# Routing on the unnormalised residual: the inverse root moves behind the router, the output projection goes by token tile

## The diff under test

The router and the gather now read `x3`, the residual without its norm. The transposes of `x3` are copied without modulation; the gain is folded into the router's weights (`wg_router`) and the shift becomes a row of 16 numbers (`shift_row`) from eight matmuls ahead of the projection. The inverse root is applied where the router's result is read, and in the selection matrix that gathers the tokens. The projection goes by token tile, with the first tile's transposes ahead of the last product and the router split in two halves by tile. Both spreads run in one place, behind the transposes `hT` of the mLSTM branch. An exponential on a constant is put ahead of the softmax's.

```diff
@@ order of units
     u.add("adacol2", 4)
-    u.add("bc2", 2, "AV")
     u.add("cols", 1)
...
     u.add("hT", 2)
+    u.add("bc2", 2, "AV")
+    u.add("bc5", 2, "AV")
...
-    u.add("out1", 4)
-
-    u.add("h2T", 4, "AV")
+    u.add("shiftrow", 1)
+    u.add("out1", 3)
+    u.add("h2T.0", 2, "A")
+    u.add("out1.last", 1)
+    u.add("h2T.1", 2, "A")
     u.add("route", 1)
-    u.add("bc5", 2, "AV")
     u.add("affT", 1)
@@ sync (weight loads)
-            sp.wait_ge(s["unit_done"], U.at("out1", 1) + 1)
+            sp.wait_ge(s["unit_done"], U.at("out1", 2) + 1)
             expert_load(0, 5)
-            sp.wait_ge(s["unit_done"], U.at("out1", 3) + 1)
+            sp.wait_ge(s["unit_done"], U.at("out1.last") + 1)
             expert_load(0, 6)
-            wait_emptied(sp, "out1")
             expert_load(0, 7)
@@ scalar
             merge_gates("merge0", 2, 8)
+            for name, dst in (("bc2", bc2), ("bc5", bc5)):
+                give(A.copy(dst[:, 0:512], take(name, 0)[:]))
...
+            for t in range(2):
+                for i in range(2):
+                    give(A.copy(hT3[:, 4 * i:4 * i + 4, t * P:(t + 1) * P],
+                                take(f"h2T.{t}", i)[:].rearrange("p (k t) -> p k t", k=4)))
             root(3, sm[:, 8:10], sm[:, 4:6])
-            modulate("h2T", hT3, 16, 0, 24)
+            A.activation(cst[:, 3:4], cst[:, 1:2], ACT.Exp)
             act.wait_ge(s["soft_arg"], 1)
             A.activation(affn.rearrange("p t e -> p (t e)"), affn.rearrange("p t e -> p (t e)"), ACT.Exp).then_inc(s["aff_exp"], 1)
-            give(A.copy(bc5[:, 0:512], take("bc5", 0)[:]))
@@ vector
             gains(16, 0, 32, C_NFFN)
-            wait_emptied(dve, "kcn")
-            give(V.tensor_copy(bc2[:, 512:1024], take("bc2", 1)[:]))
+            make_diag(5, diag5, s["bc_diag"])
             b = take("cols")
...
+            for name, dst in (("bc2", bc2), ("bc5", bc5)):
+                give(V.tensor_copy(dst[:, 512:1024], take(name, 1)[:]))
+            dve.wait_ge(s["unit_done"], U.at("bc5", 1) + 1)
             for o in range(2):
                 b = take(f"uT{o}", 1)
...
+            dve.wait_ge(s["moe_landed"], 64)
+            link(tt(wg_router, w_router, gcol[:, 16:24].unsqueeze(2).broadcast_to([P, KD, 16])))
+            dve.sem_inc(s["router_scaled"], 1)
+            give(V.tensor_copy(shift_row, take("shiftrow")[:, 0:16]))
...
             rms(3)
+
+            b = take("route")
             for t in range(2):
-                ins = V.tensor_scalar(xn2[:, t], x3[:, t], sm[:, 12 + t:13 + t], None, ALU.mult)
-            ins.then_inc(s["xn2_ready"], 1)
-            modulate("h2T", hT3, 16, 0, 24)
-            make_diag(5, diag5, s["bc_diag"])
-            dve.wait_ge(s["moe_landed"], 64)
-            b = take("route")
-            lg = b[:, 0:32].rearrange("p (t e) -> p t e", t=2)
-            link(V.tensor_reduce(sm[:, 24:26], lg, AX.X, ALU.max))
-            link(tt(affn, lg, sm[:, 24:26].unsqueeze(2).broadcast_to([P, 2, 16]), ALU.subtract))
+                ins = stt(affn[:, t], b[:, t * 16:(t + 1) * 16], sm[:, 12 + t:13 + t], shift_row, ALU.mult, ALU.add)
+            link(ins)
+            dve.sem_inc(s["freed_dve"], 1)
+            link(V.tensor_reduce(sm[:, 24:26], affn, AX.X, ALU.max))
+            link(tt(affn, affn, sm[:, 24:26].unsqueeze(2).broadcast_to([P, 2, 16]), ALU.subtract))
             dve.sem_inc(s["soft_arg"], 1)
-            dve.sem_inc(s["freed_dve"], 1)
-            give(V.tensor_copy(bc5[:, 512:1024], take("bc5", 1)[:]))
             dve.wait_ge(s["aff_exp"], 1)
...
-                tt(sel, iota.unsqueeze(1).broadcast_to([P, 2, CAP]), rank[:, 0].unsqueeze(2).broadcast_to([P, 2, CAP]),
-                   ALU.is_equal).then_inc(s["sel_ready"], 1)
+                for t in range(2):
+                    ins = V.tensor_scalar(sel[:, t], iota, rank[:, 0, t:t + 1], sm[:, 12 + t:13 + t], ALU.is_equal, ALU.mult)
+                ins.then_inc(s["sel_ready"], 1)
@@ tensor
             ada_turn(2)
-            pe.wait_ge(s["bc_diag"], 1)
-            spread("bc2", diag)
...
+            for i, (name, dg) in enumerate((("bc2", diag), ("bc5", diag5))):
+                pe.wait_ge(s["bc_diag"], i + 1)
+                spread(name, dg)
             pe.wait_ge(s["conv_done"], 12)
...
-            for n in range(2):
-                arrived(pe, S_OUT + n)
-                for t in range(2):
-                    gemm_N("out1", 2 * n + t, slot(S_OUT + n, 8, 512), 512, merged, t, KD, s["merged_ready"] if n + t == 0 else None)
-            pe.wait_ge(s["xn2_ready"], 1)
-            for i in range(4):
-                b = open_unit("h2T", i)
-                for j in range(2):
-                    for t in range(2):
-                        ins = tr(b[:, j * T + t * P:j * T + t * P + P], xn2[:, t, 2 * i + j:D:8])
-                close(ins)
+            def turn_out(t):
+                wait_emptied(pe, "out1" if t == 0 else "out1.last", 2 if t == 0 else 1)
+                for i in range(2):
+                    b = open_unit(f"h2T.{t}", i)
+                    for j in range(4):
+                        ins = tr(b[:, j * P:(j + 1) * P], x3[:, t, 4 * i + j:D:8])
+                    close(ins)
+            def route(b, t):
+                for q in range(KD):
+                    if q % 4 == 0:
+                        wait_emptied(pe, f"h2T.{t}", q // 4 + 1)
+                    ins = mm(b[:, t * 16:(t + 1) * 16], hT3[:, q, t * P:(t + 1) * P], wg_router[:, q], q == 0, q == KD - 1)
+                return ins
             pe.wait_ge(s["moe_landed"], 64)
-            wait_emptied(pe, "h2T")
+            b = open_unit("shiftrow")
+            for q in range(KD):
+                ins = mm(b[:, 0:16], adaT[:, 24 + q, 0:1].broadcast_to([P, P]), w_router[:, q], q == 0, q == KD - 1)
+            close(ins)
+            for t in range(2):
+                for n in range(2):
+                    arrived(pe, S_OUT + n)
+                    if t + n == 2:
+                        turn_out(0)
+                    gemm_N("out1.last" if t + n == 2 else "out1", 0 if t + n == 2 else 2 * t + n, slot(S_OUT + n, 8, 512), 512, merged, t, KD,
+                           s["merged_ready"] if n + t == 0 else None)
+            pe.wait_ge(s["router_scaled"], 1)
             b = open_unit("route")
-            for t in range(2):
-                for q in range(KD):
-                    ins = mm(b[:, t * 16:(t + 1) * 16], hT3[:, q, t * P:(t + 1) * P], w_router[:, q], q == 0, q == KD - 1)
-            close(ins)
-            pe.wait_ge(s["bc_diag"], 2)
-            spread("bc5", diag5)
+            route(b, 0)
+            turn_out(1)
+            close(route(b, 1))
             pe.wait_ge(s["aff_ready"], 1)
...
-                        ins = mm(bank[1][:, d * CAP:(d + 1) * CAP], xn2[:, t, d:D:8], sel[:, t], t == 0, t == 1)
+                        ins = mm(bank[1][:, d * CAP:(d + 1) * CAP], x3[:, t, d:D:8], sel[:, t], t == 0, t == 1)
```

More of the change, by code:

```diff
@@ L304, in kernel_program @@
         merged = region(0, 8, T)
-        bc2 = region(28712, D)
+        bc2 = region(23592, D)
         hm = region(25640, 8, P)
@@ L310, in kernel_program @@
         diag = region(20504, 8, P)
-        xn2 = region(4096, 2, D)
         sel = region(6144, 2, CAP)
@@ L330, in kernel_program @@
         affT = arena[0:16, 26504:26760]
-        diag5 = region(26760, 8, P)
-        bc5 = region(27784, D)
-        rjunk = region(6464, 2, T), region(28808, 2, T)
+        diag5 = region(17424, 8, P)
+        bc5 = region(28712, D)
+        wg_router = region(17072, KD, 16)
+        shift_row = region(17200, 16)
+        rjunk = region(4096, 2, T), region(4608, 2, T)
         qka = region(0, 18, T)
@@ L429, in kernel_program @@
             lo_ready x_hi out_saved y_ready exp_done x_done rot_biased yr_ready sc_ready
-            soft_arg sg_turned hT_turned aff_exp vb_landed""".split()
+            soft_arg sg_turned hT_turned aff_exp router_scaled vb_landed""".split()
         s = {n: sem(n) for n in names}
@@ L481, in kernel_program @@
         slots.append((w_rows(a["w_branch_ml"][0], 0, 4), U.at("bra3", 1)))
-        slots.append((w_cols(a["w_out"][0], 0, 512), U.at("out1", 1)))
-        slots.append((w_cols(a["w_out"][0], 512, 512), U.at("out1", 3)))
+        slots.append((w_cols(a["w_out"][0], 0, 512), U.at("out1", 2)))
+        slots.append((w_cols(a["w_out"][0], 512, 512), U.at("out1.last")))
         N_PRE = len(slots)
@@ L844, in _ @@
                 give(ins)
-            wait_emptied(act, "kcn")
-            give(A.copy(bc2[:, 0:512], take("bc2", 0)[:]))
             def merge_gates(name, n, g0):
@@ L1322, in _ @@
                 give(ins)
-            dve.wait_ge(s["unit_done"], U.at("hT", 1) + 1)
+            for name, dst in (("bc2", bc2), ("bc5", bc5)):
+                give(V.tensor_copy(dst[:, 512:1024], take(name, 1)[:]))
+            dve.wait_ge(s["unit_done"], U.at("bc5", 1) + 1)
             for o in range(2):
@@ L1359, in _ @@
```

(33 more changed lines are left out.)

## What the kernel has to compute

```python
    yx, _ = token_mixer(hx, *mix_params, rows, GRID_W, ctx_state)
    x = x + ada_x[2][:, None, :] * yx
    hx2 = modulate(rmsnorm(x, norm_ffn_g[l]), ada_x[3], ada_x[4])
    x = x + ada_x[5][:, None, :] * expert_choice_ffn(hx2, w_router[l], w_exp1[l], w_exp3[l], w_exp2[l])

def rmsnorm(x, g):
    y = x32 * lax.rsqrt(jnp.mean(x32 * x32, axis=-1, keepdims=True) + RMS_EPS)
    return y.astype(x.dtype) * g
def modulate(h, shift, scale):
    return h * (1.0 + scale[:, None, :]) + shift[:, None, :]

def expert_choice_ffn(h, w_router, w1, w3, w2):
    aff = jax.nn.softmax((h @ w_router).astype(jnp.float32), axis=-1)
    gate, idx = lax.top_k(jnp.swapaxes(aff, 1, 2), cap)   # 16 experts, 32 tokens each
    xg = h[bidx, idx]
    a = jnp.einsum('becd,edf->becf', xg, w1)
    b = jnp.einsum('becd,edf->becf', xg, w3)
    ye = jnp.einsum('becf,efd->becd', jax.nn.silu(a) * b, w2) * gate[..., None].astype(h.dtype)
    return jnp.zeros_like(h).at[bidx, idx].add(ye)
```

## Where the time went without the edit

| | us |
|---|---|
| median of 3 runs | 2568.59 (2568.52 to 2571.02) |
| the profiled execution's own time | 2571.02 |
| its span | 2569.2 |
| TensorE busy in the span | 2225.3 (87%) |
| VectorE busy | 630.4 (25%) |
| ScalarE busy | 597.8 (23%) |

### Profiler output for the unedited kernel

One profiled execution on the slowest core, in us unless ns is written; L12 is line 12 of the kernel. 1 busy time (PEld: TensorE's weight loads), 2 busy tenths in 40 slices (PEclk: granted clock), 3 DMA queues, 4 the chain that ended last, 5 costly groups with the idle time before them and its releaser, 6 DMA issues.

```text
span 2569.2 us, 33839 instructions
## 1 busy us (share of the span) xinstructions
PE 2225.3 (87%) x14900; PEld 1657.5 (65%) x14900; DVE 630.4 (25%) x1226; ACT 597.8 (23%) x666; POOL 859.6 (33%) x212
## 2 busy tenths in 40 slices
PE   6999998867776766776766999999999999999998
PEld 2678775323333222222325997998997998998997
DVE  5233433111111111111113043433112042433111
ACT  1211300000000000000002443534333443543432
POOL 1000000000000000000004764777887855677885
PEclk9999997887778777778777999999999999999999
DMA  9456324999999999999996643565655744456653
GB/s 345 122 191 235 112 99 196 392 428 428 429 429 429 429 429 429 429 428 428 428 427 220 222 139 115 164 173 196 204 183 173 249 148 131 132 173 197 191 186 131
DMA packets 236700, 680.08 MB, mean 265 GB/s; under 512 B 8748, under 2 KB 153142, under 8 KB 211313
## 3 DMA queue, kind: packets, MB, share of 16 engines
q1 hardware_dynamic: 233905, 671.54, 69.1%
q0 software_dynamic: 2400, 6.41, 1.0%
q10 hardware_dynamic: 288, 0.53, 0.1%
HBM read 673.85 MB, written 4.59 MB: 264 GB/s over the span
## 4 chain that ended last, share of the span: by engine, by line
PE 67%; DMA 27%; DVE 3%; ACT 1%; issue 1%; POOL 0%; SPq 0%; DVEq 0%; ACTq 0%
PE bank L1714 65%; DMA ring_sb<-w_exp 14%; DMA arena_sb<-w_exp 13%; PE bank L1717 2%; DVE arena_sb L1028 1%; DVE bank L1031 1%; DVE x_sb L1031 0%; POOL ring_parts L715 0%; ACT ring_parts L901 0%; DMA arena_sb<-hy_skip 0%; DVE sm_sb L1518 0%; DMA ring_sb<-w_in 0%; SPq L605 0%; DVE arena_parts L1028 0%; DVE x_sb L1028 0%
## 5 line engine op out<-in xcount | busy, mean ns | idle before, releaser
L715 POOL TENSOR_TENSOR ring_parts<-ring_sb,ring_parts 128x2048 fp32r<-128x2048 f32 x186 | 848.9, 4574 | 1387.1 <-ACT ring_parts L901 1386.8
L1714 PE MATMUL bank<-arena_sb 128*32 128x256 f32 (+8 forms) x3550 | 562.1, 546 | 146.5 <-DMA arena_sb<-w_exp 112.7
L1714 PE MATMUL bank<-hT_parts,ring_parts 128*128 128x256 f32 x3264 | 596.3, 285 | 0.0
L1714 PE MATMUL bank<-arena_parts,ring_parts 128*128 128x256 f32 x2544 | 573.2, 284 | 0.0
L1714 PEld LDWEIGHTS bank<-arena_sb 128*32 128x32 f32 (+4 forms) x3550 | 318.1, 182 | 354.0 <-DMA arena_sb<-w_exp 151.9
L1714 PEld LDWEIGHTS bank<-hT_parts,ring_parts 128*128 128x128 f32 x3264 | 511.6, 192 | 1.4 <-issue 1.3
L1714 PEld LDWEIGHTS bank<-arena_parts,ring_parts 128*128 128x128 f32 x2544 | 422.8, 192 | 0.6 <-issue 0.5
L1714 PE MATMUL bank<-ring_sb,arena_sb 128*32 128x512 f32 (+2 forms) x2336 | 302.4, 607 | 136.1 <-DMA ring_sb<-w_exp 136.1
L901 ACT CAST ring_parts<-ring_sb 128x2048 fp32r<-128x2048 f32 x186 | 349.9, 1887 | 276.8 <-DMA ring_sb<-w_ffn_gate 71.2
L1028 DVE TENSOR_TENSOR arena_sb<-bank,arena_sb 128x512 f32<-128x512 f32 (+4 forms) x209 | 129.9, 644 | 771.1 <-PE bank L1714 685.9
L1714 PEld LDWEIGHTS bank<-ring_sb,arena_sb 128*32 128x32 f32 (+1 forms) x2336 | 88.9, 126 | 341.8 <-DMA ring_sb<-w_exp 217.4
(11 more groups left out here) (211 smaller groups left out, 953.7 us busy)
## 6 DMA issues: line engine op xcount, KB each, us to landing
arena_sb<-w_exp SPq DMA_DIRECT2D x96, 2048.0 KB, 35.6
ring_sb<-w_exp SPq DMA_DIRECT2D x96, 2048.0 KB, 35.6
ring_sb<-w_in SPq DMA_DIRECT2D x112, 1024.0 KB, 5.4
ring_sb<-w_ada SPq DMA_DIRECT2D x24, 1024.0 KB, 12.2
ring_sb<-w_ffn_gate SPq DMA_DIRECT2D x22, 1024.0 KB, 5.3
ring_sb<-w_ffn_up SPq DMA_DIRECT2D x22, 1024.0 KB, 5.3
ring_sb<-w_ffn_down SPq DMA_DIRECT2D x22, 1024.0 KB, 4.8
ring_sb<-w_ret_proj SPq DMA_DIRECT2D x16, 1024.0 KB, 5.9
```

Of the source, the lines that this page charges most:

```text
L715: g.tensor_tensor(low, half(n)[0], high.bitcast(F32), ALU.subtract).then_inc(s["lo_ready"], 1)
L1714: return M.matmul(o, l, r, start=first, stop=last)
```

## Measured

The edit hardly moved the run time (-0.19%).

The change makes the kernel faster, by less than forecast: 2563.22 us median of 20 runs (2559.53 to 2569.73) against 2569.09 of 20 runs before (2564.85 to 2573.83), 5.9 us less. The ratio is 0.9981, 95% interval 0.9974 to 0.9988. The profiled execution took 2559.53 us, the lowest of all runs; that of the kernel before, at 2571.02, was in the upper part of its runs. So the two traces differ by more (spans 2557.7 and 2569.2) than the medians do.

A forecast was written before the change was run, and what follows sets the result against it. The expert stage was taken as bound by DMA (428 GB/s), so it would shift whole with the gap ahead of it. The gap's gain of 14.3 us less 4.9 put back gave net -9.4, so 2559.2 us, range 2554.5 to 2563.5.

The forecast's parts named there:

- Gap from projection to first expert: Chain of small steps between the projection's last matmul and the expert matmuls: from 35.3 to 21 us, a gain of 14.3.
- The router's end: After the projection, TensorE going straight into the router at full clock: ends about 4.8 us behind it, 17.2 before.
- the wait for the copies: Between the transposes and the second router half, TensorE waits briefly for the copies, about 0.6 us.
- Square root and reciprocal as the later input: Behind the projection, square root and its table load end near 5.4 us and become the later input.
- The softmax's wait for the spread: In the gap, the softmax no longer waits for the spread's copy, worth about 3 us.
- The gather at half clock: Ahead of the first expert, the gather stays at the low clock, as TensorE idles some 7 us ahead of it.
- Work put back ahead of the gap: On TensorE's busy path, the shift's router row, first tile's transposes and second spread cost 4.9 us together.
- The shift's row and the first transposes: On TensorE's busy path, the shift's 16 pieces cost 1.95 us and the first tile's transposes 1.0.
- The spreads: On TensorE's busy path, the second spread adds 1.95 us, while the first only changes its place.
- should start, and end, earlier by whatever the gap loses: The expert stage behind the gap, bound by DMA (428 GB/s), passes the gap's whole gain on to its end.
- The rival on the slow side: Half clock throughout, table loads exposed: additions cost about 9, gap shrinks only 7, near 2571 us; slower: 0.03.
- The chance of more than 0.2%: For the whole kernel: faster by over 0.2% 0.87, within 0.2% 0.10, slower 0.03.

## Looking back

### Why the forecast was right on the way and wrong in its size

**The cause.** The way from the output projection to the first expert became shorter, because TensorE no longer waits for the norm and its scaling between projection and router and keeps its full clock there, and because the softmax no longer waits 3.4 us for the second spread: 21.7 us in place of 35.4. Work put ahead of it takes back about 4. Over three traces of the kernel before and six of the changed one, the first gather comes 9.3 us sooner on average, counted from a point ahead of the change. Not all of it reaches the end: with both kernels ended behind the first block the gain was 6.3 us (1378.33 and 1372.03), whole it was 5.9 (2569.09 and 2563.22). Of the 3.5 us between the forecast gain of 9.4 and the measured one, a chunk of weights that arrives late near the end of the expert stage accounts for about 1.4, if the traces are typical; no stretch of the traces shows where the rest goes.

**Gap from projection to first expert: right.** The forecast had it shrink from 35.3 to 21 us, by 14.3. In the traces it shrinks from 35.4 to 21.7, by 13.7, and to 21.7 again in a second trace of the changed kernel. A trace of the kernel before, ended behind the first block, has 33.6, as part of its router ran at full clock. No run tells apart what the shorter wait and what the clock is worth: with TensorE kept busy through the norm in the kernel before, the gap was 32.4 us, but the full clock was lost half way through the router.

- The router's end: forecast 4.8 us behind the projection's, measured 5.0 (17.2 before). The forecast's own terms add up to 5.5 (1.95 + 1.0 + 0.6 + 1.95), so that 4.8 came close is partly luck: the wait for the copies was 0.2 us, not 0.6, and the rest overlaps a little. TensorE no longer idles through norm and scaling, and its clock stays at 1.00 through the router.
- Square root and reciprocal as the later input: forecast 5.4 us behind the projection, measured 5.2 (reciprocal done at 421.07).
- The softmax's wait for the spread: forecast about 3, measured 3.4. With the spreads moved alone in the kernel before, the wait was gone too, and that kernel ran at 0.9987 of before.
- The gather at half clock: as forecast, 7.82 us before and after.

**Work put back ahead of the gap: right, a little too dear.** Forecast 4.9 us. The shift's row and the first transposes moved the projection's end by 2.5, against 2.95 forecast. The spreads cost 1.6 net in the first pair of traces, against 1.95: 1.8 less ahead of the mLSTM's heads, 3.4 more behind them. Together 4.1, so the changed part gains 13.7 - 4.1 = 9.6 us in the first pair of traces, and 9.3 on average over nine, where 9.4 was forecast.

**The step that failed: that the expert stage, bound by DMA, "should start, and end, earlier by whatever the gap loses".** The sum carried the 9.4 us through the stage to the end of the kernel whole; 6.3 were left at the end of the first block and 5.9 at the end. What the stage itself loses is small. From first expert to last chunk of weights it takes 908.2 to 908.8 us in three traces, and 909.7 to 910.1 in six, among them all five of the changed kernel and its variants. A later start goes through in the same way: with the first gather of the changed kernel done twice, the first expert came 9.70 us later and the last chunk 9.72, in two traces ended behind the first block. In the same two traces TensorE ran the last chunk and the product behind it at full clock with the second gather (3.6 us to the end of the product) and largely at half clock without it (5.8). That is near the 1.9 us by which the second gather's cost shrank, from its own 7.6 us to 5.7 at the end of the first block; what took it to 3.65 in the whole kernel is not shown.

**What of the loss is seen in traces.** The weights arrive in chunks of 2 MB, paced at 4.89 us in every trace once the stream runs. The longer stage is one late chunk: 6.2 to 6.5 us behind its neighbour instead of 4.9, about 1.4 us. In the six traces with a late chunk an instruction packet was fetched in the same interval, in the three without it none was. That is an association: no run moved the packet alone, and packets earlier in the stream go without a late chunk. The Trainium skill, in "Runtime: NRT & Kernel Launch", section "Instruction fetch mechanics", says that engines fetch their next block of instructions through a DMA queue of their own, at a cost that is mostly hidden; here the packet is in the trace (0.02 MB), and the chunk beside it is 1.4 us late (6.3 against 4.9), close to the end of the stream. Behind the last chunk, up to the end of the stage's last product, the traces take 3.6 to 6.2 us (the last chunk's 32 pieces alone 1.9 at full clock, 3.6 at half). In the pair ended behind the first block the changed kernel lost 0.9 there (5.8 against 4.9), in the first pair of whole traces it gained 1.1 (5.1 against 6.2). So of the 3.5 us that the forecast lacked about 1.4 is located, and the other 2 are not. Their cause stays open: single executions of one kernel differ by more (9 to 10 us over 20 runs), and each kernel has one to three traces. The two kernels ended behind the first gather do not help: their medians differ by 11.7 us, but their five runs each spread over 7.5 and 4.4 us, and the two traced ones differ by 4.2.

**The first pair of traces flattered.** Their spans differ by 11.5 us. 2.9 of the 12.5 us by which the first expert came earlier arose before 86 us, where the two programs are the same: 16 transposes took 3.38 us at half clock in the one execution and 1.97 at full clock in the other, and the 64 pieces behind them 15.77 and 14.08. A second execution of the changed kernel had 3.50 and 15.77, and reached its first expert 10.6 us ahead of the kernel before. So a difference of two single traces is not the difference of two kernels.

**The rival on the slow side** (half clock all the way, table loads exposed, 2571 us) did not come about: the router ran at full clock in every trace of the changed kernel.

**The chance of more than 0.2% was put too high.** At 0.87 it took the local gain as the whole's. The measured gain is 1.9 per mille, just inside 0.2%, with an interval (1.2 to 2.6) that spans the bound.

### What to carry to other kernels

Here a stage that DMA paces handed an earlier or a later start on to its last chunk within 2 us, and still less than the whole came out at the end of the kernel: a late chunk and the clock of the last products took their part. So count the start's gain as an upper bound, and follow it through landmarks behind the change in several traces. Cutting the kernel off behind the stage gave a sharp number (runs within 1 to 4 us), cutting it off right behind the change did not (within 4 to 8). Moving a scale behind a matmul, so that the matmul needn't wait for the norm, paid twice here: the wait goes, and TensorE keeps its clock. Before a difference of two traces is read as the change's, compare them in a stretch that the change doesn't touch.

### What the runs showed of the hardware that was not expected

The clock did not come back in the gather. Done twice, its 64 pieces kept TensorE and the weight loads busy without a pause (15.40 of 15.40 us, 15.30 for the loads), and the granted clock was 0.50, the lower of the two levels, from beginning to end. And in the kernel before with the filler transposes the full clock was lost in the middle of the router, with TensorE busy for 4.52 of the 6.10 us ahead of the fall. The Trainium skill, in "TensorE: Matmul & The Clock Gate", section "What's actually happening", says that "activity releases the throttle"; in the gather TensorE was busy all the time, and no release is seen there.

The last chunk's 32 pieces took 3.64 us at a granted clock of 0.50 in the changed kernel ended behind the first block, and 1.93 at 1.00 when the first gather was done twice. TensorE had waited 4.39 us for that chunk in the first case and 1.41 in the second.

Single executions of one program differed by up to 3.5 us in the same stretch: the 16 transposes at 68 us took 1.97 us in one execution of the changed kernel and 3.50 in another, and the products at 86 us began at 85.72 and 89.19. By the pieces on the gates (160.72 and 162.57) 1.6 of these 3.5 us had been made up again.
